# Mixer C's relative bias: from identity matmuls on TensorE to a multiplication of the probabilities on VectorE

## The chip, the cores and the metric

One Trainium2 chip, all 8 NeuronCores, one launch. The time is the device time of the slowest core in microseconds. Cores 0 to 3 each take one sample of group (ii) (noisy latents), cores 4 to 7 each take four prompts of group (i); all run the same program on other data, and no core talks to another.

## The reference, cut to what matters

Four layers. Each layer normalises the 1024 x 1024 stream, projects it, runs three attention mixers A, B and C, gates and sums their outputs, projects, and applies a squared-ReLU MLP. The change is inside mixer C, the 2-D neighbourhood attention with 8 heads of 64 and a learned relative bias:

```
bias  = rel_bias[:, dr_idx, dc_idx];  bias = where(in_win, bias, NEG)
s_lat = einsum(q, k_window) * D**-0.5 + bias
s_ctx = einsum(q, k_ctx)    * D**-0.5
p     = softmax(concat(s_lat, s_ctx));  o = p_lat @ v + p_ctx @ v_ctx
```

The bias (and the -30000 that stands for "outside the window" in columns) depends on the head, the row distance and the two columns. Rows outside the window are taken out by a separate mask of zeros and ones.

## The kernel before, in words

Five engines run five programs written out by hand; semaphores order them, and each engine works strictly in its own program order. A layer has a head (`pe_head`: A's projections), a **stream** of 216 attention steps, a merge (`pe_merge`: gates and branch projections), an output projection and an MLP. Steps 0 to 79 are mixer A, 80 to 159 mixer B, 160 to 215 mixer C (`STEPS`).

A step holds 512 score columns for each of two heads (a tile `j` of Q carries two heads on the two halves of the partitions). Mixer C has eight units (four tiles `j` times two halves `qp` of the queries) of seven steps: two on context keys, five on latent keys. The five are the **biased** steps, 40 in a layer; two of each unit's five (16 in a layer) also have a row mask (`st.mask`).

In slot `n` of the stream TensorE (`pe_stream`) issues the scores of step `n` (`pe_scores`, matmuls at L707) into one of two pairs of PSUM banks, after waiting for the exponential of step `n-2`; then a **fill**, if the slot has one (L802: two matmuls of a projection of C, in slots up to 184; L594: a part of the next layer's modulation; L792: a turned unit output); then the values (`pe_values`, L748) of step `n-3`. ScalarE (`act_stream`, `act_exp`) takes the exponential of both banks in one instruction, at L1009 without a bias operand and at L1012 with a per-partition one, into a ring `pring` of six bf16 tiles. VectorE (`dve_stream`) reads finished units, evicts the fills and masks the 16 masked steps of C (`dve_mask`, L1218: two instructions of 512 columns, bf16 probabilities times an f32 mask broadcast from `sm`). Values of a masked step wait for that.

For a biased step TensorE opens both banks with a matmul of `identb` (8 times the identity) with a window of the bias table (L702, 128 x 512 each, `start=True`), and the scores add to it. The tables of tile `j` (two heads, 1792 bf16 columns) lie in two places of `nf`, so tables 2 and 3 replace 0 and 1.

The POOL queue issues weights (`pool_weights`, L1477) and tables (`pool_bias`, L1509) in the order of `WBLK`, each weight block waiting for the last matmul of the block that held its slot of the four-slot ring. In the stream's last part that order is, in layers 0 to 2: table 2, the modulation blocks 0 to 3 of the next layer, the first gate block `("g", l, 0, 0)`, table 3. Modulation block 0 is used up in slot 188, and its slot of the ring is where `("g", l, 0, 0)` goes. In layer 3, which has no next modulation, table 3 stands behind `("g", 3, 0, 1)`, whose place is free long before. `identb` stays in use for L792.

Of the kernel before, what the change touches and what calls it, by code (L numbers as in the profile page):

```python
# [10 lines left out]
BF16 = mybir.dt.bfloat16  # L11
# [45 lines left out]
QBOFF, KBOFF, VBOFF = 16896, 20992, 22272  # L57
NP = 6
CTXW = {"A": (0, 4, 512), "B": (512, 1, 128), "C": (640, 4, 512)}
MIXES = ("A", "B", "C")  # L60

# [109 lines left out]
LAG = 3  # L171

# [200 lines left out]
def build(known):  # L373
    nc = bass.Bass("TRN2", target_bir_lowering=False)
    es = ExitStack()
    with es:
# [98 lines left out]
        ONE = tally("pool_ones")  # L475

# [10 lines left out]
        s_rb = [dsem("ld_rb0"), dsem("ld_rb1")]  # L487
# [44 lines left out]
        def ECt(h, c0, c1):  # L532
            o = h % 4 * 896
            return nf[:, :, :].rearrange("p a b -> p (a b)").bitcast(BF16)[:, o + c0: o + c1]
# [136 lines left out]
        def pe_scores(pe, l, i):  # L671
# [21 lines left out]
            cbias = mix == "C" and st.parts[0][0] < 8  # L693
            if cbias:
                if st.qp == 0 and STEPS[i - 1].parts[0][0] == 9:
                    pe.wait_ge(s_rb[st.j % 2], 16 * (2 * l + st.j // 2 + 1))
                k1, q0, _, _ = st.parts[0]
                u0 = (6 - 2 * k1 + 8 * st.qp) * 64 + q0
                for x in range(2):
                    t = ECt(2 * st.j + x, u0, u0 + 128)  # L700
                    b = bass.AP(t.tensor, t.offset, [list(t.ap[0]), [128, 2], [1, 256]])
                    pe.matmul(ps[:, 2 * (i % 2) + x, :], identb[:, :], b, start=True, stop=False)  # L702
            for kt, q0, n, o in st.parts:
                stop = not cbias or o + n == 512
                for x in range(2):
                    p = slice(64 * x, 64 * x + 64)
                    mm = pe.matmul(ps[:, 2 * (i % 2) + x, o:o + n],  # L707
                                   KT(mix, st.j, kt * 128, (kt + 1) * 128)[p, :],
                                   QT(mix, st.j, st.qp * 512 + q0, st.qp * 512 + q0 + n)[p, :], start=not cbias,
                                   stop=stop)  # L710
            mm.then_inc(SCD.sem, SCD.done((l, i)))

        def pe_values(pe, l, which):


            for i in which:
# [3 lines left out]
                if st.mask is not None:  # L720
                    pe.wait_ge(PRM.sem, PRM.at(l, i))
# [292 lines left out]

        def act_unit_square(act, l, g):
            act.wait_ge(AND.sem, AND.at("d", l, g))
            act.activation(out=rs[:, 1, :], in_=rs[:, 0, :], func=AF.Square).then_inc(SQD.sem, SQD.done(("sub", l, g)))
# [193 lines left out]
        def dve_mask(dve, l, i):  # L1211

            st = STEPS[i]
            dve.wait_ge(EXP.sem, EXP.at(l, i))
            o = smc("fm", st.mask, st.mask + 8)
            for x in range(2):
                p = pring[:, i % NP, x, :].rearrange("p (r c) -> p r c", r=8)
                mm = dve.tensor_tensor(out=p, in0=p, in1=o.unsqueeze(2).broadcast_to([128, 8, 64]), op=ALU.mult)  # L1218
            mm.then_inc(PRM.sem, PRM.done((l, i)))
# [135 lines left out]
        def dve_stream(dve, l):  # L1355
            for n in range(NS + 8):
# [3 lines left out]
                if n < NS and STEPS[n].mask is not None:  # L1360
                    dve_mask(dve, l, n)
# [141 lines left out]
        def pool_bias(pool, l, j):  # L1503

            if j >= 2:
                pool.wait_ge(SCD.sem, SCD.at(l, NA + NB + 14 * (j - 1) - 1))
            else:
                pool.wait_ge(HTD.sem, HTD.at(l, 0, 7, 1))
            pool.dma_start(out=ECt(2 * j, 0, 1792), in_=rbx_d[l, :, j * 1792:(j + 1) * 1792]).then_inc(  # L1509
                s_rb[j % 2], 16)  # L1510

        def gpsimd_program(pool):
            for i, (b, _) in enumerate(WBLK):
# [275 lines left out]
```

## Time and profile before

| what | value |
|---|---|
| runs | 2919.9, 3347.3 and 3221.23 us, median 3221.23 |
| span of the profiled execution, slowest core (3) | 2915.3 us |
| spans of the eight cores | 2907.2 to 2915.3 us, granted clock 0.996 to 0.998 |
| PE busy | 2789.2 us, 96% |
| DVE busy | 1328.3 us, 46% |
| ACT busy | 1546.0 us, 53% |
| POOL busy | 146.0 us, 5% |
| chain of waits that ended last | PE 88%, DVE 4%, issue 3%, ACT 2% |

The profile's times are microseconds from the start of the span; engines are PE (TensorE; PEld its weight loads), DVE (VectorE), ACT (ScalarE), POOL (GpSimd) and SP (the queue of stores). L702 is line 702 of the kernel. Matmuls overlap, so a sum of their durations is more than the engine's time: start-to-start distances are what a step costs. Shares over the whole span mix stages with different limits; the 75 us of mixer C in each layer are read by themselves.

### The profile page before, as it was taken

To read this page: it belongs to the slowest core of one execution; us is meant where nothing else is said; L and a number is where in the kernel's file an instruction comes from. 1 tells how busy PE (TensorE), PEld (TensorE's weight loads), DVE (VectorE), ACT (ScalarE), POOL (GpSimd) and SP (SyncE) were. 2 spreads that over 40 slices of the span, in tenths; PEclk is the share of its full clock that TensorE was granted. 3 is DMA by queue.
4 is the path that set the end of the run, shared out by engine and by line. 5 is a ranking of instruction groups with operands and counts; after the bars stand their busy time and mean duration, and the time that the engine had idled before them with its cause. 6 is when DMAs were issued, how large, how long until landed. Compare 5 with 4: busy or idle time off the path is not lost.

```text
span 2915.3 us, 57701 instructions; the slowest of 8 cores (2907.2 to 2915.3 us)
## 1 busy us (share of the span) xinstructions
PE 2789.2 (96%) x21024; PEld 1367.0 (47%) x21024; DVE 1328.3 (46%) x2263; ACT 1546.0 (53%) x1971; POOL 146.0 (5%) x282
## 2 busy tenths in 40 slices
PE   1899999999999999999999999999999999999998
PEld 0355544444455544444445554444444555444443
DVE  0665444532277444453146735445216654445312
ACT  1698862431279874253048897235206988625311
POOL 0000000000010000000000000000001000000000
PEclk9999999999999999999999999999999999999999
DMA  9375164444365544433447436344434751244432
GB/s 193 84 124 110 44 109 77 80 82 78 69 130 98 102 86 77 87 73 73 75 92 137 87 76 108 66 80 87 73 73 102 126 108 49 53 79 75 87 73 73
DMA packets 80748, 259.09 MB, mean 89 GB/s; under 512 B 21600, under 2 KB 30944, under 8 KB 61536
## 3 DMA queue, kind: packets, MB, share of 16 engines
q0 software_dynamic: 50912, 207.18, 41.2%
q1 hardware_dynamic: 29568, 48.23, 4.6%
q8 instruction: 182, 2.98, 0.4%
q14 instruction: 86, 0.70, 0.1%
HBM read 420.59 MB, written 41.94 MB: 159 GB/s over the span
## 4 chain that ended last, share of the span: by engine, by line
PE 88%; DVE 4%; issue 3%; ACT 2%; SPq 1%; DMA 1%; DVEq 0%; ACTq 0%
PE psall L886 15%; PE psall L899 15%; PE psall L832 11%; PE psall L748 9%; PE psall L707 8%; PE psall L802 7%; PE psall L842 6%; PE psall L870 4%; PE psall L642 3%; PE psall L813 2%; PE psall L702 2%; PE psall L594 1%; SPq L1541 1%; DMA xT_s<-xT 1%; PE psall L792 1%
## 5 line engine op out<-in xcount | busy, mean ns | idle before, releaser
L1012 ACT ACTIVATE pring<-psall,sm_s 128x1024 bf16<-128x1024 f32 x480 | 524.6, 1118 | 92.0 <-PE psall L707 84.9
L899 PE MATMUL psall<-arena,wring 128*128 128x512 bf16 x2048 | 452.5, 379 | 0.0
L886 PE MATMUL psall<-hT_s,wring 128*128 128x512 bf16 x2048 | 444.0, 379 | 0.0
L1009 ACT ACTIVATE pring<-psall 128x1024 bf16<-128x1024 f32 x384 | 390.4, 1024 | 50.5 <-PE psall L707 45.4
L748 PEld LDWEIGHTS psall<-arena,pring 128*128 128x128 bf16 x6912 | 346.0, 98 | 145.8 <-issue 53.2
L748 PE MATMUL psall<-arena,pring 128*128 128x65 bf16 (+1 forms) x6912 | 407.6, 203 | 6.9 <-DVE raw L1254 3.0
L832 PE MATMUL psall<-hT_s,wring 128*128 128x512 bf16 x1536 | 362.8, 379 | 0.0
L934 ACT ACTIVATE sqb<-xT_s 128x512 bf16<-128x512 f32 x144 | 89.8, 626 | 498.7 <-DVE xT_s L1401 443.7
L707 PE MATMUL psall<-arena 64*128 64x256 bf16 (+1 forms) x2560 | 339.7, 314 | 11.5 <-ACT pring L1009 6.4
L1068 ACT ACTIVATE rf<-psall,sm_s 128x512 f32<-128x512 f32 x192 | 131.9, 687 | 356.8 <-PE psall L832 356.7
L886 PEld LDWEIGHTS psall<-hT_s,wring 128*128 128x128 bf16 x2048 | 200.4, 98 | 241.8 <-issue 1.3
L899 PEld LDWEIGHTS psall<-arena,wring 128*128 128x128 bf16 x2048 | 200.4, 98 | 241.6
L1416 DVE TENSOR_TENSOR arena<-rf 128x512 bf16<-128x512 f32 x256 | 177.0, 692 | 248.6 <-ACT rf L1086 248.5
L1086 ACT ACTIVATE rf<-psall 128x512 f32<-128x512 f32 x256 | 152.6, 596 | 259.6 <-PE psall L886 255.4
L1401 DVE SCALAR_TENSOR_TENSOR xT_s<-psall,mT,xT_s 128x512 f32<-128x512 f32 x128 | 95.7, 750 | 415.3 <-PE psall L899 368.6
L802 PE MATMUL psall<-hT_s,wring 128*128 128x512 bf16 x832 | 252.8, 385 | 4.3 <-DVE arena L1333 3.4
L832 PEld LDWEIGHTS psall<-hT_s,wring 128*128 128x128 bf16 x1536 | 149.6, 98 | 178.4
L842 PE MATMUL psall<-arena,wring 128*128 128x512 bf16 x768 | 197.1, 379 | 0.0
L707 PEld LDWEIGHTS psall<-arena 64*128 64x128 bf16 x2560 | 93.3, 93 | 165.8 <-issue 119.9
L1385 DVE TENSOR_TENSOR raw<-psall,rf 128x512 f32<-128x512 f32 x128 | 88.5, 692 | 150.9 <-PE psall L842 145.5
L642 PE MATMUL psall<-hT_s,wring 128*128 128x512 bf16 x512 | 120.7, 386 | 5.3 <-ACT hT_s L951 4.4
L870 PE MATMUL psall<-arena,wring 128*128 128x512 bf16 x512 | 119.6, 379 | 0.0
(108 smaller groups left out, 2336.6 us busy)
## 6 DMA issues: line engine op xcount, KB each, us to landing
wring<-w_ff POOLq DMA_DIRECT2D x64, 1024.0 KB, 8.0
wring<-w_mod POOLq DMA_DIRECT2D x48, 1024.0 KB, 13.3
wring<-w_gb POOLq DMA_DIRECT2D x48, 768.0 KB, 6.8
wring<-w_qkv POOLq DMA_DIRECT2D x28, 1024.0 KB, 8.9
nv<-stage SPq DMA_DIRECT2D x72, 256.0 KB, 2.4
nkT<-stage SPq DMA_DIRECT2D x72, 256.0 KB, 2.2
wring<-w_o POOLq DMA_DIRECT2D x8, 1024.0 KB, 7.9
nf<-rbx POOLq DMA_DIRECT2D x16, 448.0 KB, 14.0
```

What stands on the lines that cost most here:

```text
L642: mm = pe.matmul(bank(name), wv[:, k, j * 128:(j + 1) * 128], hT[:, k, h * 512:(h + 1) * 512], start=k == 0, stop=k == 7)
L707: mm = pe.matmul(ps[:, 2 * (i % 2) + x, o:o + n], KT(mix, st.j, kt * 128, (kt + 1) * 128)[p, :], QT(mix, st.j, st.qp * 512 + q0, st.qp * 5 ...
L748: mm = pe.matmul(value_sums(mix, x, c), pring[:, i % NP, x, e:e + 128], V_and_one(mix, kt, st.j, x), start=st.first and opens, stop=st.las ...
L802: mm = pe.matmul(out, wv[:, k, j * 128:(j + 1) * 128], hT[:, k, h * 512:(h + 1) * 512], start=k == 0, stop=k == 7)
L832: i = pe.matmul(bank(("G", l, c, h, br)), gv[:, k, c % 2 * 128:(c % 2 + 1) * 128], hT[:, k, h * 512:(h + 1) * 512], start=k == 0, stop=k == 7)
L842: i = pe.matmul(bank(("B", l, c, h, br)), bv[:, k, c % 2 * 128:(c % 2 + 1) * 128], OT(br * 4 + k, h * 512, (h + 1) * 512), start=k == 0, s ...
L870: mm = pe.matmul(bank(("O", l, c, h)), wv[:, k, (c % 4) * 128:(c % 4 + 1) * 128], YT(k, h * 512, (h + 1) * 512), start=k == 0, stop=k == 7)
L886: mm = pe.matmul(bank(("F", l, j, h)), wv[:, k, j % 4 * 128:(j % 4 + 1) * 128], hT[:, k, h * 512:(h + 1) * 512], start=k == 0, stop=k == 7)
L899: mm = pe.matmul(bank(("E", l, c, h)), wv[:, j, :], arena[:, j * 1024 + h * 512:j * 1024 + (h + 1) * 512], start=j == 0, stop=j == 31)
L1009: act.activation(out=pring[:, i % NP, :, :], in_=ps[:, 2 * (i % 2):2 * (i % 2) + 2, :], func=AF.Exp, scale=0.125).then_inc(EXP.sem, EXP.do ...
L1012: act.activation(out=pring[:, i % NP, :, :], in_=ps[:, 2 * (i % 2):2 * (i % 2) + 2, :], func=AF.Exp, bias=smc("mb", st.col), scale=0.125). ...
L1416: dve.tensor_tensor(out=arena[:, j * 1024 + h * 512:j * 1024 + (h + 1) * 512], in0=rf[:, n % 4, :], in1=rf[:, n % 4, :], op=ALU.mult).then ...
```

## The change

- The two identity matmuls of each biased step are gone; all score matmuls now open and close their banks themselves.
- ScalarE takes the exponential of each table once a layer, in place (`act_table`), behind the exponentials of steps 146, 160, 170 and 192 for tables 0 to 3. It waits there for the table's DMA.
- VectorE multiplies each biased step's probabilities by the window of the exponentiated table (one instruction of 128 x 1024, all bf16), and, where the step is masked, in a second instruction by a bf16 mask. Values of all 40 biased steps wait for it.
- GpSimd spreads the four row masks to 128 x 512 bf16 once a layer (`pool_masks`), into `tmpb` and `sqb`.
- Table 2 has a place of its own and is requested with 0 and 1; table 3 takes the place of table 0 and waits for the last multiplication of tile 0 (step 173) in place of the scores of step 187. Its place in the POOL queue stays.

```diff
+TBOFF = 14496
+TABLE_AT = {146: 0, 160: 1, 170: 2, 192: 3}
+def biased(st):
+    return st.mix == "C" and st.parts[0][0] < 8
+MASKS = sorted({st.mask for st in STEPS if st.mask is not None})
...
-        def ECt(h, c0, c1):
-            o = h % 4 * 896
+        def bias_table(j):
+            if j == 2:
+                return arena[:, TBOFF:TBOFF + 1792]
+            o = (0, 1792, 0, 0)[j]
+            return nf[:, :, :].rearrange("p a b -> p (a b)").bitcast(BF16)[:, o:o + 1792]
+        def spread_mask(m):
+            return tmpb[:, m, :] if m < 2 else sqb[:, m - 2, :]
...
-            if cbias:
-                if st.qp == 0 and STEPS[i - 1].parts[0][0] == 9:
-                    pe.wait_ge(s_rb[st.j % 2], 16 * (2 * l + st.j // 2 + 1))
-                k1, q0, _, _ = st.parts[0]
-                u0 = (6 - 2 * k1 + 8 * st.qp) * 64 + q0
-                for x in range(2):
-                    t = ECt(2 * st.j + x, u0, u0 + 128)
-                    b = bass.AP(t.tensor, t.offset, [list(t.ap[0]), [128, 2], [1, 256]])
-                    pe.matmul(ps[:, 2 * (i % 2) + x, :], identb[:, :], b, start=True, stop=False)
...
-                if st.mask is not None:
+                if biased(st):
                     pe.wait_ge(PRM.sem, PRM.at(l, i))
...
+        def act_table(act, l, j):
+            act.wait_ge(s_rb[j], 16 * (l + 1))
+            act.activation(out=bias_table(j), in_=bias_table(j), func=AF.Exp).then_inc(TBE.sem, TBE.done((l, j)))
...
             for n in range(NS):
                 act_exp(act, l, n)
+                if n in TABLE_AT:
+                    act_table(act, l, TABLE_AT[n])
...
             dve.wait_ge(EXP.sem, EXP.at(l, i))
-            o = smc("fm", st.mask, st.mask + 8)
-            for x in range(2):
-                p = pring[:, i % NP, x, :].rearrange("p (r c) -> p r c", r=8)
-                mm = dve.tensor_tensor(out=p, in0=p, in1=o.unsqueeze(2).broadcast_to([128, 8, 64]), op=ALU.mult)
+            if st.qp == 0 and STEPS[i - 1].parts[0][0] == 9:
+                dve.wait_ge(TBE.sem, TBE.at(l, st.j))
+                if st.j == 0:
+                    dve.wait_ge(MSK.sem, MSK.at(l))
+            b = part_view(t[:, u0:u0 + 1], ((896, 2), (128, 2), (1, 256)))
+            p = pring[:, i % NP, :, :].rearrange("p x (a b) -> p x a b", a=2)
+            mm = dve.tensor_tensor(out=p, in0=p, in1=b, op=ALU.mult)
...
+            dve.wait_ge(PRM.sem, PRM.at("b", l, i))
+            m = part_view(spread_mask(MASKS.index(st.mask)), ((0, 2), (1, 512)))
+            dve.tensor_tensor(out=p, in0=p, in1=m, op=ALU.mult).then_inc(PRM.sem, PRM.done((l, i)))
...
         def pool_bias(pool, l, j):
-            if j >= 2:
-                pool.wait_ge(SCD.sem, SCD.at(l, NA + NB + 14 * (j - 1) - 1))
+            if j == 3:
+                pool.wait_ge(PRM.sem, PRM.at(l, NA + NB + 13))
...
+        def pool_masks(pool, l):
+            pool.wait_ge(AUX.sem, AUX.at("Q", l, "B", "q", 3, 1))
+            for m, o in enumerate(MASKS):
+                mm = pool.tensor_copy(out=spread_mask(m).rearrange("p (r c) -> p r c", r=8),
+                                      in_=smc("fm", o, o + 8).unsqueeze(2).broadcast_to([128, 8, 64]))
...
                 if b == ("q", l, "C"):
                     pool_context(pool, l, "C")
-                    pool_bias(pool, l, 0)
-                    pool_bias(pool, l, 1)
-                if b == ("g", DEPTH - 1, 0, 0) or b[0] == "mod" and l and b[2] == 0:
-                    pool_bias(pool, l if b[0] == "g" else l - 1, 2)
+                    for j in range(3):
+                        pool_bias(pool, l, j)
+                    pool_masks(pool, l)
                 if b == ("g", l, 0, 1 if l == DEPTH - 1 else 0):
                     pool_bias(pool, l, 3)
```

## Rows read from the trace of the kernel before

**Rows 1.** The page, parts 1 (busy time) and 4 (chain, shares of the span)

```profile
PE 2789.2 (96%) x21024; PEld 1367.0 (47%) x21024; DVE 1328.3 (46%) x2263; ACT 1546.0 (53%) x1971; POOL 146.0 (5%) x282
...
PE 88%; DVE 4%; issue 3%; ACT 2%; SPq 1%; DMA 1%; DVEq 0%; ACTq 0%
```

**Rows 2.** Busy time by stretch: B and C of layer 2, C of layer 3

```profile
core 3: us, PE busy (x) PEld busy (x) DVE busy (x) ACT busy (x) POOL busy (x), PEclk, DMA share, GB/s
1745.20:1783.60 38.40, 37.57 (x403) 17.44 (x402) 20.20 (x36) 27.64 (x27) 2.11 (x4) 1.00 0.45 90
1783.60:1819.70 36.10, 34.01 (x529) 17.83 (x527) 17.89 (x36) 29.98 (x30) 2.65 (x5) 1.00 0.75 129
1641.00:1745.20 104.20, 100.77 (x1201) 54.95 (x1199) 49.54 (x92) 94.02 (x98) 5.42 (x10) 1.00 0.40 82
2449.90:2488.20 38.30, 37.53 (x403) 17.42 (x402) 20.18 (x36) 27.63 (x27) 1.06 (x2) 1.00 0.25 55
2488.20:2522.70 34.50, 30.99 (x400) 14.73 (x398) 17.49 (x31) 29.97 (x30) 1.59 (x3) 1.00 0.32 61
```

**Rows 3.** ScalarE in order of time (start, us, instructions, [idle before]): B, then biased

```profile
1736.19 4.44 ACT L1012 ACTIVATE pring<-psall,sm_s 128x1024 bf16<-128x1024 f32 x4
...
1747.93 1.02 ACT L1009 ACTIVATE pring<-psall 128x1024 bf16<-128x1024 f32 x1 [0.52 <-PE psall L707]
1749.47 1.11 ACT L1012 ACTIVATE pring<-psall,sm_s 128x1024 bf16<-128x1024 f32 x1 [0.52 <-PE psall L707]
```

**Rows 4.** ScalarE in order of time, two close pairs in layer 2

```profile
1793.89 1.11 ACT L1012 ACTIVATE pring<-psall,sm_s 128x1024 bf16<-128x1024 f32 x1 [0.71 <-PE psall L707]
1794.90 1.93 ACT L1009 ACTIVATE pring<-psall 128x1024 bf16<-128x1024 f32 x2
```

**Rows 5.** Groups of instructions by line (busy us, mean ns of one), ScalarE

```profile
L1009 ACT ACTIVATE pring<-psall 128x1024 bf16<-128x1024 f32 x384 | 390.4, 1024 | 50.5 <-PE psall L707 45.4 <-issue 0.3
L982 ACT ACTIVATE tmpb<-psall 128x512 bf16<-128x512 f32 x64 | 38.2, 596 | 35.8 <-PE psall L642 34.2 <-PE psall L621 1.6
L971 ACT ACTIVATE arena<-stage 128x512 bf16<-128x512 f32 x32 | 20.1, 628 | 0.0
```

**Rows 6.** Groups of instructions by line, TensorE's bias matmuls and VectorE

```profile
L702 PE MATMUL psall<-nf,identb 128*128 128x512 bf16 x320 | 95.3, 379 | 7.8 <-ACT pring L1009 5.4 <-ACT pring L1012 2.4
...
L1218 DVE TENSOR_TENSOR pring<-pring,sm_s 128x512 bf16<-128x512 bf16 x128 | 82.6, 687 | 68.3 <-ACT pring L1012 68.3
L1251 DVE TENSOR_TENSOR raw<-psall,rr 128x768 f32<-128x768 f32 x32 | 30.6, 958 | 1.6
L1317 DVE CAST arena<-stage 128x512 bf16<-128x512 f32 x32 | 13.7, 428 | 3.3
```

**Rows 7.** The POOL queue in order of time, layer 2

```profile
1781.84 0.53 POOL L1477 DMA_DIRECT2D wring<-w_mod  x1 [12.15 <-PE psall L802]
1786.85 0.53 POOL L1477 DMA_DIRECT2D wring<-w_gb  x1 [4.48 <-PE psall L594]
1787.37 0.54 POOL L1509 DMA_DIRECT2D nf<-rbx  x1
```

**Rows 8.** Landing of table 3 (L1509), layers 0, 1, 2 and 3 in turn

```profile
DMA to landing us min/median/max: 12.6/12.6/12.6
...
DMA to landing us min/median/max: 12.9/12.9/12.9
...
DMA to landing us min/median/max: 11.4/11.4/11.4
...
DMA to landing us min/median/max: 7.0/7.0/7.0
```

**Rows 9.** Groups of instructions by line, GpSimd's largest copy

```profile
L1500 POOL COPY arena<-cones 128x16 bf16<-128x16 bf16 x4 | 1.6, 406 | 0.0
```

**Rows 10.** Layer 1: a stretch by busy time, TensorE in order of time

```profile
1091.00:1094.40 3.40, 3.40 (x43) 1.63 (x41) 0.00 (x0) 2.05 (x2) 0.53 (x1) 0.50 1.02 139
...
1092.78 1.04 PE L702 MATMUL psall<-nf,identb 128*128 128x512 bf16 x2
```

More of the change, by code:

```diff
@@ L475, in build @@
         ONE = tally("pool_ones")
+        MSK = tally("pool_masks")
+        TBE = tally("table_exp_done")
         def dsem(name):
@@ L486, in build @@
         s_cv = [dsem(f"ld_cv{m}") for m in MIXES]
-        s_rb = [dsem("ld_rb0"), dsem("ld_rb1")]
+        s_rb = [dsem("ld_rb0"), dsem("ld_rb1"), dsem("ld_rb2"), dsem("ld_rb3")]
         s_st = [dsem(f"stored{i}") for i in range(NSTG)]
@@ L692, in pe_scores @@
                     pe.wait_ge(s_ck[MIXES.index(mix)], 16 * (l + 1))
-            cbias = mix == "C" and st.parts[0][0] < 8
-            if cbias:
-                if st.qp == 0 and STEPS[i - 1].parts[0][0] == 9:
-                    pe.wait_ge(s_rb[st.j % 2], 16 * (2 * l + st.j // 2 + 1))
-                k1, q0, _, _ = st.parts[0]
-                u0 = (6 - 2 * k1 + 8 * st.qp) * 64 + q0
-                for x in range(2):
-                    t = ECt(2 * st.j + x, u0, u0 + 128)
-                    b = bass.AP(t.tensor, t.offset, [list(t.ap[0]), [128, 2], [1, 256]])
-                    pe.matmul(ps[:, 2 * (i % 2) + x, :], identb[:, :], b, start=True, stop=False)
             for kt, q0, n, o in st.parts:
-                stop = not cbias or o + n == 512
                 for x in range(2):
@@ L708, in pe_scores @@
                                    KT(mix, st.j, kt * 128, (kt + 1) * 128)[p, :],
-                                   QT(mix, st.j, st.qp * 512 + q0, st.qp * 512 + q0 + n)[p, :], start=not cbias,
-                                   stop=stop)
+                                   QT(mix, st.j, st.qp * 512 + q0, st.qp * 512 + q0 + n)[p, :], start=True, stop=True)
             mm.then_inc(SCD.sem, SCD.done((l, i)))
@@ L1214, in dve_mask @@
             dve.wait_ge(EXP.sem, EXP.at(l, i))
-            o = smc("fm", st.mask, st.mask + 8)
-            for x in range(2):
-                p = pring[:, i % NP, x, :].rearrange("p (r c) -> p r c", r=8)
-                mm = dve.tensor_tensor(out=p, in0=p, in1=o.unsqueeze(2).broadcast_to([128, 8, 64]), op=ALU.mult)
-            mm.then_inc(PRM.sem, PRM.done((l, i)))
+            if st.qp == 0 and STEPS[i - 1].parts[0][0] == 9:
+                dve.wait_ge(TBE.sem, TBE.at(l, st.j))
+                if st.j == 0:
+                    dve.wait_ge(MSK.sem, MSK.at(l))
+            k1, q0, _, _ = st.parts[0]
+            t = bias_table(st.j)
+            u0 = (6 - 2 * k1 + 8 * st.qp) * 64 + q0
+            b = part_view(t[:, u0:u0 + 1], ((896, 2), (128, 2), (1, 256)))
+            p = pring[:, i % NP, :, :].rearrange("p x (a b) -> p x a b", a=2)
+            mm = dve.tensor_tensor(out=p, in0=p, in1=b, op=ALU.mult)
+            if st.mask is None:
+                mm.then_inc(PRM.sem, PRM.done((l, i)))
+                return
+            mm.then_inc(PRM.sem, PRM.done(("b", l, i)))
+            dve.wait_ge(PRM.sem, PRM.at("b", l, i))
+            p = pring[:, i % NP, :, :]
+            m = part_view(spread_mask(MASKS.index(st.mask)), ((0, 2), (1, 512)))
+            dve.tensor_tensor(out=p, in0=p, in1=m, op=ALU.mult).then_inc(PRM.sem, PRM.done((l, i)))
         def dve_unit_mod(dve, l, mix, g):
@@ L1359, in dve_stream @@
                         dve_unit_read(dve, l, mix, g)
-                if n < NS and STEPS[n].mask is not None:
+                if n < NS and biased(STEPS[n]):
                     dve_mask(dve, l, n)
```

5 lines of the change are left out of this document (2 added, 3 removed).

## The prediction

> **What bounds the kernel now.** First the page: PE is busy 96% of the span and carries 88% of the chain [rows 1], so work taken off TensorE looks like time. But an average over stages says nothing of mixer C, the only stage that changes, so the busy times by stretch come next [rows 2]. C of layer 2 runs from 1745.2 to 1819.7 (exponential of step 160 to that of step 215), 74.5 us. I cut it in two: (a) steps 160 to 185, 38.4 us, where TensorE also has projections to fill in, and (b) steps 186 to 214, 36.1 us, where it has hardly any. PE is busy 37.6 of 38.4 and 34.0 of 36.1: C is bound by TensorE in both. ScalarE stands close behind, 27.6 and 30.0. VectorE has 20.2 and 17.9. In layer 3 the parts are 38.3 and 34.5 us. Layer 2 stands below for layers 0 to 2.
>
> Last ScalarE in order of time shows what a step costs. In B, with fill and without bias, four exponentials take 4.44 us, 1.11 us a step. In C two biased steps with a fill start 1.54 us apart, the engine idle 0.52 before each for the scores [rows 3]. So a bias costs TensorE 0.43 us; 320 matmuls [rows 6] are 40 steps a layer.
>
> **What ScalarE could do if nothing held it** decides what can be gained. Behind an L1012 the next exponential starts 1.01 us later; two L1009 in 1.93 us, the second lasting 1.02, start 0.91 apart [rows 4, 5]. (a) holds 15 L1009 and 11 L1012, 24.8 us; (b) 16 and 13, 27.7 us.
>
> **Removed.** (a) has 19 biased steps' matmuls, (b) 21 (80 in C of a layer, less two of the neighbour step I count in (a)). TensorE's part becomes 38.4 - 19 x 0.43 = 30.2 us, and 36.1 - 21 x 0.43 = 27.1 us.
>
> **Added on ScalarE: four table exponentials a layer.** None is in the trace. A column costs (1024 - 596)/512 = 0.836 ns, and 512 columns from SBUF 628 ns [rows 5], so 1792 take 0.628 + 1280 x 0.000836 = 1.70 us; the columns alone, 1.50, are the lower end.
> - Tables 0 to 2 (steps 146, 160, 170) fall where TensorE sets the pace. An exponential may end late by about 0.85 us before the scores two steps on feel it (two steps of 1.11, less 0.33 for scores, less 1.02 for itself). Each table then costs about 0.8 us; the ends are 0 and 1.70. One is in B, two in (a): (a) is 30.2 + 1.6 = 31.8 us, B 0.8 longer. ScalarE's own (a), 24.8 + 3.4 = 28.2, is below it.
> - Table 3 (step 192) falls in (b), where ScalarE is the longest: 27.7 + 1.7 = 29.4 us.
>
> **The wait that the change adds, and I think it decides.** ScalarE waits for table 3's DMA behind step 192, with the exponentials of 193 to 215 queued behind that wait, and TensorE and VectorE behind them. When can the DMA be issued? The new wait for step 173 is harmless, but its place in the POOL queue remains: in layers 0 to 2 behind the gate block, whose ring slot is free only when TensorE has used modulation block 0, in slot 188. The POOL rows show it: gate block at 1786.85 after 4.48 us idle for TensorE's L594, the table 0.52 later [rows 7]. Landing takes 12.6, 12.9 and 11.4 us there, behind two other large loads [rows 8]; mean 12.3. Before, the table was first used at step 204. After: from the end of modulation block 0 to the gate's issue some 0.7 us, 0.5 to the table's, 12.3 to landing, 13.5 in all. In the same time ScalarE needs from there to the end of step 192 six exponentials less TensorE's 0.75 us in slot 188: 4 x 0.91 + 2 x 1.01 - 0.75 = 4.9 us. It stands for 13.5 - 4.9 = 8.6 us. So (b) is 29.4 + 8.6 = 38.0 us in layers 0 to 2. In layer 3 the table is behind a gate block with an early place, issued at step 173, lands in 7.0 us [rows 8] and is there: (b) 29.4.
>
> **Added on VectorE: 56 instructions of 1024 columns in C of a layer, for 32 of 512.** Each of today's masks, with one f32 operand, takes 687 ns. 768 columns take 958, so a column at that pace is 1.06 ns and 1024 take 1.23 us, the upper end. The cast within SBUF does 512 in 428 ns, half the pace per column above a fixed part; 428 + 512 x 0.53 gives 0.70 us, the lower [rows 6]. The first shares the operation but not the operand types, the second shows that a faster pace exists. I take 0.70, since the f32 operand, the one thing that set L1218 apart from an all-16-bit instruction, is gone. The sum does not hang on the exact value: VectorE's other work in C is 38.1 less 32 x 0.65 (pairs overlap a little), 17.3 us, and 17.3 + 56 x 0.70 = 56.5 us lies under the 69.8 us that (a) and (b) now take. It would become the bound at 0.94 us each; in (a) alone, 27 instructions beside 11 us of other work, at 0.77.
>
> The Trainium skill ("VectorE: DVE Perf Modes", The perf-mode tier table) lets a two-input operation with all operands 16-bit in SBUF run at two elements a cycle and gives 1224 ns for 2048 of them; by its figures 1024 are an estimate of 0.69 us, and the sum would be the same. No row here has such an instruction.
>
> Latency on VectorE: values run three slots behind, some 2 us after the exponential, and a masked step needs 1.4 us of VectorE. That is hidden by the lag; without it each masked step would cost up to 0.7 us, 16 a layer.
>
> **GpSimd** spreads four masks. 16 columns take 406 ns [rows 9]; 32 times that is 13 us each at most, 52 us for four, at least 1.6 us. They come about slot 100 and are used in slot 164, 70 us on; the weights queued behind them serve slot 186. Cost nothing. Table 2's earlier request frees two modulation loads from their hold; nothing waited on those.
>
> **The end.** The merge's first matmuls follow the scores of 215, which wait for the exponential of 213; with ScalarE the bound they start one step less 0.35 us ahead of it: 0.6 us gained.
>
> **The clock.** In layer 1 it was at its lower level, 1.2 GHz (granted share 0.50), for 3.4 us in stretch (b), and two bias matmuls there took 1.04 us [rows 10]. That stretch gets thinner for TensorE, and has 8.6 us of standing still. A lower clock costs little while ScalarE is the bound; I charge 1.5 us a layer, 6 in all, between 0 and the rival's price below.
>
> **The sum.** Layers 0 to 2: (a) +6.6, B -0.8, (b) -1.9, end +0.6: 4.5 us gained each. Layer 3: 6.5 - 0.8 + 5.1 + 0.6 = 11.4. Together 24.9, less 6 for the clock: 19 us off a span of 2915.3. The execution itself took a few us more; it belongs with the run of 2919.9, not with the median of 3221.23, and the forecast is for executions of its kind: 2919.9 - 19 = **2901 us**, within 2% (2% is 58 us, about what a measurement can tell). Chance 0.55.
>
> **Rivals.**
> 1. Table 3 is in time. For it: the DMA engines might be less loaded, since one modulation load and table 2 went earlier; against: the issue is tied to slot 188 and even a landing of 7.0 us [rows 8] leaves 3.3 us of stand. Without any, 3 x 8.6 = 26 us more gained: 2875 us. Chance 0.17.
> 2. **VectorE is the bound (the other side).** If its multiplications run at 1.23 us, C needs 17.3 + 68.9 = 86 us in place of 74.5 (72.8 in layer 3): 12 x 3 + 13 = 49 us lost, 3 for the tables in B, and some 3 us a layer of the stand for table 3 that it can't make up: 2980 us. It decides from 0.94 us an instruction. For it: no two-source row of this trace beats 1.06 ns a column; against: the operand types. Chance 0.10.
> 3. The clock stays low through (b). TensorE's 27.1 us double to 54 in place of 36.1, for a loss of 18 us a layer (15 in layer 3) less the other gains of about 6: 12 x 3 + 10 = 46 us, 2966 us; with parts of it anything between. For it: rows 10, and a thinner stretch; against: one dip in four layers before. Chance 0.15. The Trainium skill ("TensorE: Matmul & The Clock Gate", HAM oscillation) warns that stretches of waiting between matmuls drop the clock; no row here has a stand of this length in mid-stream.
> 4. TensorE stays the bound and gets all back: 160 x 0.43 = 69 us, 2851 us. ScalarE's 27.7 us against 27.1 in (b) leaves it 0.03.
>
> **Range.** 2868 to 2950 holds the forecast with the price ends of tables (3 us a layer either way) and of landing, rival 1 and the milder half of 3. **Faster by over 2%** 0.07 (rival 4, and rival 1 with no clock loss), **slower** 0.09 (most of rival 2, the edge of 3), **within** 0.84.
>
> **What would show it.** After: L702 gone; ScalarE with 16 table exponentials of about 1.7 us; in layers 0 to 2 an idle of 7 to 10 us on ScalarE before the fourth, released by the table's DMA, none in layer 3; the multiplication at 0.70 us; (a) near 32 us, (b) near 38 and 29; clock dips in (b). I am wrong if the DMA lands before step 192, if VectorE exceeds 0.94 us, or if TensorE's idle in (b) is released by VectorE.

## The result: slower by 0.6%

The changed kernel ran in 2933.0 to 2936.2 us; against the kernel before the ratio is 1.0062 with a 95% interval of 1.0048 to 1.0076, some 18 us more. Forecast were 2901 us, 19 us less than before, and a change within 2%. The time lies in the range, but the kernel became slower where it was to become faster. Times and ratios, here and below, are of executions in which no half of the chip ran slower than the other (a fourth execution of this kernel that wasn't one took 2961.9 us), and in the first four experiments, where one half always ran slower from the merge on, they are the mean of the other half's cores, some 2913 us for the kernel before. The profiled execution has a span of 2935.1 us, 19.8 more than before, so the two traces can be set against each other without a correction.

The page of the changed kernel, busy time and chain, answers to [rows 1]:

```profile
PE 2752.3 (94%) x20704; PEld 1369.6 (47%) x20704; DVE 1392.7 (47%) x2359; ACT 1562.9 (53%) x1987; POOL 155.7 (5%) x298
...
PE 83%; DVE 6%; ACT 4%; issue 4%; DMA 3%; another core or an unknown queue 0%; DVEq 0%; SPq 0%; ACTq 0%; POOL 0%; POOLq 0%
```

The 320 bias matmuls are gone (21024 to 20704), yet PE's busy time fell by 37 us only, where 320 x 0.298 (the 95.3 us of [rows 6]) were removed: other matmuls have become longer. PE's share of the chain went from 88% to 83%, and DVE and DMA have come up. The mean granted clock fell from 0.996 to 0.977 (core 3 before, core 0 after).

The busy time by stretch answers to [rows 2], with the second part cut once more: steps 160 to 185, 186 to 192 and 193 to 214 of layer 2, and the same three of layer 3:

```profile
core 0: us, PE busy (x) PEld busy (x) DVE busy (x) ACT busy (x) POOL busy (x), PEclk, DMA share, GB/s
1760.20:1795.30 35.10, 29.93 (x360) 15.51 (x358) 25.46 (x44) 29.58 (x29) 1.06 (x2) 1.00 0.25 54
1795.30:1812.80 17.50, 7.74 (x156) 5.31 (x156) 8.03 (x14) 8.51 (x10) 1.06 (x2) 0.82 0.75 132
1812.80:1840.90 28.10, 25.88 (x330) 15.51 (x331) 19.05 (x35) 22.91 (x23) 1.59 (x3) 0.51 0.53 78
2472.50:2507.80 35.30, 29.97 (x360) 15.51 (x358) 25.23 (x43) 29.62 (x28) 1.59 (x3) 1.00 0.30 59
2507.80:2518.60 10.80, 7.76 (x108) 4.68 (x108) 8.10 (x14) 8.64 (x10) 0.00 (x0) 0.84 0.48 74
2518.60:2541.20 22.60, 16.87 (x252) 9.97 (x252) 17.90 (x31) 21.85 (x24) 0.00 (x0) 0.92 0.01 2
```

Three things are to be seen. The first part took 35.1 us, better than the 38.4 of before but not the 31.8 of the sum. The second, 17.5 us, has PE busy for 7.7 and ACT for 8.5: somebody stood still. The third ran at a granted clock of 0.51, the lower of the two levels (1.2 GHz) nearly throughout; layer 3, at 0.92, took 22.6.

The same cut over all cores gives the account; times in us, in brackets how much of it was at the lower clock:

| stretch | before | after | forecast, after less before | measured |
|---|---|---|---|---|
| layers 0 to 2, each: B | 96.9 | 98.1 | +0.8 | +1.2 |
| steps 160 to 185 | 38.3 | 35.0 | -6.6 | -3.3 |
| 186 to 192 | 8.7 (0.0) | 17.9 (11.4) | the two together: | +9.2 |
| 193 to 214 | 27.6 (0.1) | 27.5 (23.9) | +1.9, and +1.5 for the clock | -0.1 |
| 215 to the next layer | 428.2 | 428.6 | -0.6 | +0.4 |
| layer 3: B | 96.6 | 98.1 | +0.8 | +1.5 |
| steps 160 to 185 | 38.3 | 35.3 | -6.6 | -3.0 |
| 186 to 192 | 8.3 (0.0) | 10.2 (1.3) | the two together: | +1.9 |
| 193 to 214 | 26.1 (0.0) | 23.6 (7.7) | -5.1, and +1.5 for the clock | -2.5 |

Three layers at +7.4 and one at -2.1 are +20, the 19.8 between the spans. The table leaves out the end of layer 3 behind step 215 (+1.3 us) and mixer A (-1.2 us in all four layers); they cancel. The 32 stretches from step 193 to 215 of the changed kernel (8 cores, 4 layers, 22.4 to 28.7 us long) lie on a line: 22.0 us plus 0.229 us for every us at the lower clock. Layers 0 to 2 by themselves give 0.21, layer 3 by itself 0.25, so the slope doesn't come from the difference between the layers. By the line, 23.9 us of it cost 5.5 us a layer in layers 0 to 2, and 7.7 cost 1.8 in layer 3.

**What the change added**, by line, answers to [rows 5, 6] (multiplication, mask, table exponential):

```profile
L1237 DVE TENSOR_TENSOR pring<-pring,nf 128x1024 bf16<-128x1024 bf16 x120 | 81.0, 686 | 15.0 <-ACT pring L1018 9.9 <-ACT pring L1015 5.0
L1245 DVE TENSOR_TENSOR pring<-pring,tmpb 128x1024 bf16<-128x1024 bf16 x32 | 22.2, 692 | 3.3
...
L1024 ACT ACTIVATE nf<-nf 128x1792 bf16<-128x1792 bf16 x12 | 20.3, 1692 | 20.1 <-DMA nf<-rbx 20.1
```

686 and 692 ns for 0.70 us forecast, 1.69 us for 1.70. The last column is the wait: 20.1 us in three stands, 6.7 each, put down to the table's DMA. In order of time on GpSimd, VectorE, ScalarE and TensorE's scores in layer 2 it looks so:

```profile
1799.82 0.53 POOL L1503 DMA_DIRECT2D wring<-w_gb  x1 [5.18 <-PE psall L612]
1800.35 0.54 POOL L1535 DMA_DIRECT2D nf<-rbx  x1
...
1811.16 1.70 ACT L1024 ACTIVATE nf<-nf 128x1792 bf16<-128x1792 bf16 x1 [7.11 <-DMA nf<-rbx]
...
1813.88 0.69 DVE L1237 TENSOR_TENSOR pring<-pring,arena 128x1024 bf16<-128x1024 bf16 x1 [8.23 <-ACT pring L1015]
1814.13 0.61 PE L714 MATMUL psall<-arena 64*128 64x512 bf16 x2 [8.88 <-ACT pring L1015]
```

The gate block goes out, the table 0.53 us behind it as in [rows 7], and lands 10.7 us later; ScalarE has stood 7.11 us for it, VectorE 8.23 and TensorE 8.88 behind ScalarE. The scores that follow take 0.61 us in place of the 0.39 they take elsewhere: the clock is down.

**The first part.** TensorE's waits in steps 160 to 185 of layer 3:

```profile
PE psall L798 <- DVE arena L1337: 2.2, 2, 1.3
PE psall L798 <- DVE stage L1341: 1.1, 1, 1.1
PE psall L714 <- ACT pring L1018: 0.9, 1, 0.9
PE psall L714 <- ACT pring L1015: 0.8, 1, 0.8
```

L798 are the transposes that serve as fill; they wait for VectorE to copy out what stands in their PSUM bank (its eviction, L1337 or L1341). In order of time one such place in layer 3:

```profile
2479.05 0.69 DVE L1237 TENSOR_TENSOR pring<-pring,nf 128x1024 bf16<-128x1024 bf16 x1 [0.31 <-ACT pring L1018]
...
2479.84 0.69 DVE L1245 TENSOR_TENSOR pring<-pring,tmpb 128x1024 bf16<-128x1024 bf16 x1
...
2480.45 0.69 DVE L1337 CAST arena<-psall 128x512 bf16<-128x512 f32 x1
...
2481.39 0.38 PE L798 MATMUL psall<-identb,sqb 128*128 128x128 bf16 x4 [0.91 <-DVE arena L1337]
...
2482.80 1.02 ACT L1015 ACTIVATE pring<-psall 128x1024 bf16<-128x1024 f32 x1 [1.59 <-PE psall L714]
```

VectorE's order has the multiplication ahead of the eviction in every slot. The multiplication waits for its exponential, then 0.69 and 0.69 us of multiplying and masking pass, and only then comes the eviction, TensorE behind it with the next scores in its queue, and ScalarE idle 1.59 us for these. VectorE is 72% busy there and no bound by its work; it is late by its order.

### The profile page after: what moved, and what is told of

It reads as the page before. It is cut to its first block, busy times and chain, and to the rows that moved or that the text cites. A ratio compares the mean times of both kernels' runs of the same rounds, so it can differ in the third digit from the quotient of the medians.

```text
span 2935.1 us, 57469 instructions; the slowest of 8 cores (2929.1 to 2935.1 us)
## 1 busy us (share of the span) xinstructions
PE 2752.3 (94%) x20704; PEld 1369.6 (47%) x20704; DVE 1392.7 (47%) x2359; ACT 1562.9 (53%) x1987; POOL 155.7 (5%) x298
## 4 chain that ended last, share of the span: by engine, by line
PE 83%; DVE 6%; ACT 4%; issue 4%; DMA 3%; another core or an unknown queue 0%; DVEq 0%; SPq 0%; ACTq 0%; POOL 0%; POOLq 0%
PE psall L905 15%; PE psall L892 15%; PE psall L838 11%; PE psall L754 9%; PE psall L714 7%; PE psall L848 6%; PE psall L808 5%; PE psall L876 4%; PE psall L660 3%; PE psall L819 2%; ACT pring L1015 2%; DMA xT_s<-xT 2%; ACT pring L1018 1%; PE psall L612 1%; DMA nf<-rbx 1%
## 5 line engine op out<-in xcount | busy, mean ns | idle before, releaser
L754 PEld LDWEIGHTS psall<-arena,pring 128*128 128x128 bf16 x6912 | 357.9, 100 | 159.8 <-issue 69.0
L754 PE MATMUL psall<-arena,pring 128*128 128x65 bf16 (+1 forms) x6912 | 421.0, 207 | 11.3 <-DVE raw L1280 4.4
L1015 ACT ACTIVATE pring<-psall 128x1024 bf16<-128x1024 f32 x384 | 391.3, 1024 | 55.4 <-PE psall L714 49.4
L714 PE MATMUL psall<-arena 64*128 64x256 bf16 (+1 forms) x2560 | 354.9, 327 | 53.1 <-ACT pring L1015 38.8
```

The costliest lines, as they stand in the source:

```text
L714: mm = pe.matmul(ps[:, 2 * (i % 2) + x, o:o + n], KT(mix, st.j, kt * 128, (kt + 1) * 128)[p, :], QT(mix, st.j, st.qp * 512 + q0, st.qp * 5 ...
L754: mm = pe.matmul(value_sums(mix, x, c), pring[:, i % NP, x, e:e + 128], V_and_one(mix, kt, st.j, x), start=st.first and opens, stop=st.las ...
L1015: act.activation(out=pring[:, i % NP, :, :], in_=ps[:, 2 * (i % 2):2 * (i % 2) + 2, :], func=AF.Exp, scale=0.125).then_inc(EXP.sem, EXP.do ...
```

## The experiments

Diffs are against the changed kernel where nothing else is said. Theories W and C, which several expectations name, are explained in the first.

**Is it the stand, and does the stand take the clock down?** Table 3 requested behind an earlier modulation block.

```
-                if b == ("g", l, 0, 1 if l == DEPTH - 1 else 0):
+                if l == DEPTH - 1 and b == ("g", l, 0, 1):
...
+                if b[0] == "mod" and l and b[2] == 2:
+                    pool_bias(pool, l - 1, 3)
```

> Table 3 requested before the modulation block 3 of the next layer in place of behind the first gate block (layers 0 to 2), nothing else. Theory W (the wait for table 3 is the loss, and TensorE's clock falls because of it): the 7 us stand of ScalarE goes, the long low-clock stretches go with it, part (b) of C falls from 45 us to the 33 us of layer 3: 3 x 12 = 36 us less, 2900 us. Theory C (the thin stretch itself drops the clock, wait or no wait): only the stand goes, low-clock stretches of tens of us stay in (b): 2936 - 21 = 2915 us. If neither counts: 2936.

Some 2907 us, 0.998 of before, halfway between what the two theories give. The stretches decide between them. The stand is gone and steps 186 to 192 went from 17.9 to 11.5 us, 6.4 a layer. Layer 2, the three parts by busy time:

```profile
1746.30:1781.40 35.10, 29.91 (x360) 15.50 (x358) 25.48 (x44) 29.59 (x29) 1.59 (x3) 1.00 0.30 67
1781.40:1793.20 11.80, 10.21 (x146) 6.55 (x148) 7.85 (x14) 8.83 (x10) 0.53 (x1) 0.59 0.91 152
1793.20:1821.50 28.30, 26.98 (x344) 16.08 (x345) 19.12 (x36) 22.96 (x24) 1.59 (x3) 0.51 0.49 87
```

The wait is confirmed as worth 19 us in three layers. The lower clock stays, 22.0 us of steps 193 to 214, so it doesn't need the stand. The trace of the changed kernel says the same: in 17 of 24 cases (8 cores, layers 0 to 2) the clock had already fallen once before ScalarE began to stand, in layer 0 of core 0 for instance at 372.9 us, 2 us behind the start of step 186 and 8 us ahead of the stand.

**The matmuls back, without the bias.** Two 128x512 identity matmuls ahead of the scores of each biased step, their result overwritten.

```
+            if biased(st):
+                for x in range(2):
+                    pe.matmul(ps[:, 2 * (i % 2) + x, :], identb[:, :], KT(mix, st.j, 0, 512), start=True, stop=True)
```

> The changed kernel with two 128 x 512 identity matmuls put back in each biased step, on keys, into the banks that the scores then overwrite: TensorE's load is that of before, all else is the changed kernel. Theory C: the clock stays at its upper level apart from the wait for table 3; what the 160 matmul pairs cost is then seen without it: at most 69 us more if TensorE sets the pace everywhere, but 15 us or less if the clock's fall had eaten the gain: 2940 to 2950 us. Theory W: the clock still falls at the wait, and the time is 2936 + 4 x 10 = 2976 us or more.

Some 2954 us, more than theory C gave and less than theory W. Steps 160 to 185 rose to 39.9, the price of these matmuls. Layer 2, steps 186 to 192 and 193 to 214:

```profile
1806.10:1822.80 16.70, 10.63 (x168) 5.81 (x168) 6.95 (x13) 8.83 (x9) 1.06 (x2) 0.99 0.79 139
1822.80:1853.00 30.20, 27.28 (x362) 13.33 (x363) 19.35 (x36) 22.90 (x24) 1.59 (x3) 0.83 0.45 80
```

With the stand still there (17.3 us for the first of them), the lower clock shrank from 23.9 to 6.7 us of the last part, and this took 28.4 us on the mean, 0.9 more than in the changed kernel, which has some 32 matmuls fewer in it. That is the missing gain in one pair of numbers: in this part the change swapped matmuls for a lower clock at nearly the same price. The 6.7 us that are left, for 0.1 in the kernel before, have the stand ahead of them; so it may take the clock down too, for a smaller part.

**VectorE's order.** The multiplication issued behind the slot's fills and evictions.

```
-                if n < NS and biased(STEPS[n]):
-                    dve_mask(dve, l, n)
...
+                if n < NS and biased(STEPS[n]):
+                    dve_mask(dve, l, n)
```

> VectorE's program in the stream with the multiplication of step n behind the fills of slot n in place of ahead of them. Theory V (evictions wait in VectorE's order behind a multiplication that waits for the exponential, and TensorE's turned outputs wait for the bank): (a) falls from 35 us to 32, TensorE's waits at the transposing matmuls go: 2936 - 4 x 3 = 2924 us. If (a) is long for another reason (the table exponentials): 2936 within 3 us.

Some 2914 us, the time of the kernel before. Steps 160 to 185 went from 35.0 to 31.7 us, in layer 3 from 35.3 to 32.0: the 31.8 of the prediction's sum. The first part of layer 2 by busy time, and TensorE's waits in it:

```profile
1756.20:1788.00 31.80, 29.50 (x360) 15.49 (x358) 25.18 (x44) 29.56 (x29) 1.06 (x2) 1.00 0.27 59
...
PE psall L714 <- ACT pring L1018: 0.9, 1, 0.9
PE psall L714 <- ACT pring L1015: 0.8, 1, 0.8
PE psall L798 <- issue: 0.2, 1, 0.2
```

No engine does less; the transposes' waits for VectorE are gone. ScalarE is now busy 29.6 and TensorE 29.5 of the 31.8 us, so neither has much to give alone.

**Without the tables' exponentials and ScalarE's waits for them.** The probabilities are multiplied by themselves, so this kernel leaves the bias out. VectorE waits for a table's DMA in ScalarE's place, at the table's first use (step 204 for table 3).

```
-                if n in TABLE_AT:
-                    act_table(act, l, TABLE_AT[n])
...
-            mm = dve.tensor_tensor(out=p, in0=p, in1=b, op=ALU.mult)
+            mm = dve.tensor_tensor(out=p, in0=p, in1=p, op=ALU.mult)
```

> No table exponentials and no wait of ScalarE for a table; VectorE multiplies the probabilities by themselves in place of the table (same size and type), so the bias is left out. Theory W: 21 us of stand and about 16 us of table exponentials go, and the clock's fall with the stand: 2936 - 37 - 15 = 2884 us. Theory C: (b) is still thin, low-clock stretches stay: 2899 us. If the table exponentials in (a) cost nothing: 2909 us.

Some 2887 us. B 97.1 (98.1 with its table), steps 160 to 185 32.8 (35.0 with two): a table costs 1.0 to 1.1 us where TensorE sets the pace, not 0.8. Steps 186 to 192 and 193 to 214 of layer 2:

```profile
1767.80:1776.60 8.80, 6.38 (x125) 4.34 (x126) 6.87 (x13) 6.75 (x8) 1.05 (x2) 1.00 0.85 130
1776.60:1801.10 24.50, 20.52 (x366) 13.28 (x364) 20.39 (x38) 21.77 (x24) 1.59 (x3) 0.90 0.74 137
```

No stand anywhere, and still 8.9 us of the last part at the lower clock on the mean of these cores. On the core shown it fell at 1796.1 us, behind 19.6 us of the last part in which TensorE was busy for 16.2 and never waited longer than 0.8. The time is near theory W's 2884, but the clock didn't stay up as W has it. Nor did it fall as far as with the early table, which has no stand either and 22.0 us at the lower clock: without the table exponentials TensorE lost less of its clock, and why wasn't looked into further.

**Both repairs together** (table early, fills first), on another chip than the four above.

> Both single edits together: table 3 requested early, fills ahead of the multiplication on VectorE. If the two are independent, their gains add: 6.4 us in (b) of layers 0 to 2, and 3.3 us in (a) of all four: 19 + 13 = 32 us less than the changed kernel, about 15 us or 0.5% below the kernel before. The low clock in (b) stays (theory C), 20 us and more of each layer's (b).

2896.7 to 2900.5 us, 0.9927 (0.9909 to 0.9945) of before, 21 us where 15 were expected. The repairs do a little more than add up: 31.7 and 10.2 us for the first two parts, 27.1 (21.0 at the lower clock) for the third. The second had 11.5 us with the early table alone, so VectorE's order costs 1.3 us there too once the stand doesn't hide it (and 0.7 in layer 3, 10.2 us to 9.4).

**One filler ahead of the scores of every step of C from 186 on**, on top of both repairs.

```
+            if mix == "C" and i >= 186:
+                pe.matmul(ps[:, 2 * (i % 2), :], identb[:, :], KT(mix, st.j, 0, 512), start=True, stop=True)
```

> The run before plus work that serves nothing: one 128 x 512 identity matmul ahead of the scores of each step from 186 on, 30 a layer, 0.22 us each at the full clock, into a bank that the scores overwrite. Theory C (the thin stretch keeps TensorE's clock low, and that sets (b)'s pace): the clock stays up, steps 193 to 215 fall from 27 to 23 us in spite of the added work, 4 x 4 = 16 us less than the run before. If the low clock costs nothing: no change or 26 us more.

2896.8 to 2897.8 us, 0.9921 (0.9903 to 0.9939). The clock is up (0.997; 1.0 us at the lower level) and steps 193 to 214 took 25.4 us in place of 27.1, with 30 matmuls a layer more. The clock did as expected, but instead of 16 us the whole gained 2, less than the two intervals can tell apart: the fillers cost nearly what the clock gave back.

**Two fillers in the biased steps from 186 on**, on top of both repairs.

> As the run before, but two such matmuls in the biased steps from 186 on alone: TensorE's load in (b) as in the kernel before the change. Theory C: clock up, but TensorE is then as full as before the change: steps 193 to 215 take 25 to 27 us, (a) 31.7: within 5 us of the run without fillers.

2908.0 to 2909.8 us, 0.9961 (0.9945 to 0.9976): 27.1 us in steps 193 to 214 at the upper clock. 44 fillers a layer cost what the lower clock had, and the whole is 10 us above the run without fillers, where 5 were expected at most.

**Half and half**: tiles 0 and 1 by multiplication, tiles 2 and 3 by bias matmuls as before, both repairs.

```
-TABLE_AT = {146: 0, 160: 1, 170: 2, 192: 3}
+TABLE_AT = {146: 0, 160: 1}
...
+            cbias = biased(st) and st.j >= 2
...
+                    pe.matmul(ps[:, 2 * (i % 2) + x, :], identb[:, :], b, start=True, stop=False)
```

> The bias of tiles 0 and 1 by multiplication, that of tiles 2 and 3 by identity matmuls as before the change (raw tables, no table exponential for them); fills ahead of the multiplication and table 3 early as in the run before. (a) takes 31 us (one table exponential fewer), (b) the 35 to 36 us of the kernel before at the upper clock, B 1 us more: (6.9 - 1) x 4 = 24 us below the kernel before the change, ratio 0.992. If VectorE's lateness or the clock counts in (b) even so: 0.996.

2902.7 to 2905.6 us, 0.9946 (0.9929 to 0.9964). Steps 160 to 185 took 30.7, the least of all; 193 to 214 took 28.3 with the clock up (1.0 us at the lower level). Steps 186 to 214 come to 38.4 us, over the forecast 35 to 36 and over the 36.4 of the kernel before; why wasn't looked into, and the time lies between the two that were expected.

**Fillers where TensorE waits anyway**: two in four of seven slots, behind the slot's scores and ahead of its values, into a bank that is free (TensorE waits for that in the first slot of the four), on top of both repairs.

```
+                if n >= 189 and (n - 189) % 7 < 4 and n < 216:
...
+                    for _ in range(2):
+                        pe.matmul(ps[:, 7 - g % 2, :], identb[:, :], KT("C", STEPS[n].j, 0, 512), start=True, stop=True)
```

> Early table and fills first (as e5_early_and_fills), and in steps 189 to 215 of every layer two 128x512 identity matmuls in four of every seven slots, put behind the scores of the step ahead and in front of its values, where TensorE otherwise waits. Theory that the thin stretch lowers the clock and that the place of the filler decides its cost: the granted clock stays at 1.00 through steps 186 to 215, and since the scores are not delayed, the stretch 193 to 215 comes to about 23 to 24 us a layer, against 27.1 without fillers and 25.4 with one ahead of the scores of each step; in all some 2885 to 2892 us, 0.989 of before. Rival, that a filler costs its 0.22 us wherever it stands, or holds the values back: 25.5 us or more in that stretch, 2897 us or more, no better than 0.992 of before.

2897.7 to 2905.1 us, 0.9947 (0.9925 to 0.9970). A miss: steps 193 to 214 took 26.3 us, 4.4 of them at the lower clock, on the mean of all cores. On a core where the clock was up throughout they took 25.8:

```profile
1773.00:1798.80 25.80, 23.01 (x360) 13.41 (x357) 18.32 (x35) 22.65 (x23) 1.59 (x3) 1.00 0.64 100
```

A filler behind the scores is not free; it stands ahead of values and fills in TensorE's order. That is the expectation's rival, and 25.8 us with the clock up bears it out. On other cores the clock fell as well; which of the two costs more wasn't separated.

**One filler ahead of the scores in the biased steps alone**, on top of both repairs. The recorded text calls these steps masked; the edit has all 22 biased steps of a layer from 186 on, as its count says.

```
+            if biased(st) and i >= 186:
+                pe.matmul(ps[:, 2 * (i % 2), :], identb[:, :], KT(mix, st.j, 0, 512), start=True, stop=True)
```

> Early table and fills first (as e5_early_and_fills), and one 128x512 identity matmul ahead of the scores of the masked steps alone from step 186 on, about 22 in a layer instead of the 30 of e6_one_filler. If a little more TensorE work is enough to keep the granted clock up, it is 0.995 or more and the stretch 193 to 215 takes 24 to 25 us a layer; 2893 to 2896 us, 0.991 of before. If the unmasked steps' share is needed, the clock falls for 10 us or more in that stretch, which then takes 25.5 to 26.5 us; 2898 to 2903 us, 0.993 of before.

2886.7 to 2890.6 us apart from one run of 2904.5, 0.9911 (0.9882 to 0.9940): the lowest ratio, 26 us below the kernel before. Its interval overlaps those of the last experiments with both repairs, so that it is the fastest isn't shown by whole times. The stretches are clearer: steps 193 to 214 took 24.3 us (0.9 at the lower clock) in place of 27.1 (21.0) without fillers, on the mean, and the earlier parts agree within 0.3 us. The trace of one core of each shows the lower clock against 16 fillers. Without (both repairs), steps 186 to 192 and 193 to 214 of layer 2, and TensorE's work in the latter by line and form (mean ns of one behind the busy time):

```profile
1770.70:1780.30 9.60, 7.91 (x156) 5.40 (x156) 7.79 (x14) 8.33 (x10) 0.53 (x1) 1.00 1.01 159
1780.30:1808.60 28.30, 26.01 (x329) 15.59 (x330) 19.41 (x37) 23.01 (x24) 1.59 (x3) 0.52 0.56 101
...
L754 PE MATMUL psall<-arena,pring 128*128 128x65 bf16 x165 | 12.2, 243 | 0.0
L714 PE MATMUL psall<-arena 64*128 64x256 bf16 x60 | 9.1, 403 | 0.9 <-ACT pring L1018 0.6 <-ACT pring L1015 0.2
L714 PE MATMUL psall<-arena 64*128 64x512 bf16 x12 | 3.7, 603 | 1.5 <-ACT pring L1015 1.5
```

With one filler in each biased step (L712; the scores are L716 here, the values L756):

```profile
1761.70:1771.80 10.10, 8.23 (x150) 5.22 (x150) 7.77 (x15) 8.65 (x10) 0.53 (x1) 1.00 0.96 138
1771.80:1795.50 23.70, 21.90 (x363) 12.52 (x360) 18.67 (x36) 22.37 (x23) 1.59 (x3) 1.00 0.66 113
...
L756 PE MATMUL psall<-arena,pring 128*128 128x65 bf16 x179 | 8.9, 194 | 0.0
L716 PE MATMUL psall<-arena 64*128 64x256 bf16 x64 | 6.3, 274 | 0.0
L712 PE MATMUL psall<-arena,identb 128*128 128x512 bf16 x16 | 6.0, 377 | 1.5 <-ACT pring L1020 0.8 <-ACT pring L1017 0.6
```

Ahead of the fall (at 1781.3 us) TensorE was busy 7.9 of 9.6 us in the first row, its longest wait 1.1 us, and then waited 1.5 us for an exponential. Then scores went from 0.274 to 0.403 us and values from 0.194 to 0.243, and the stretch from 23.7 to 28.3, though the faster one does more. ScalarE is 22.4 of 23.7 busy: this is near the bound that the sum had in mind.

**The changed kernel beside these two, on their chip.**

> The changed kernel once more, to stand beside these two on one chip. If its slowdown belongs to the kernel and not to a chip: 2933 to 2937 us, 1.005 to 1.007 of before, granted clock 0.977, with the stretch 193 to 215 of layers 0 to 2 at about 27.5 us, most of it at the lower clock. If it belonged to the chip: within 0.2% of before, or a clock of 0.99 and up.

2930.5 to 2935.6 us, 1.0055 (1.0035 to 1.0075), 26.8 us in steps 193 to 214 of layers 0 to 2, 20.7 at the lower clock. The slowdown belongs to the kernel.

**The filler alone, no repair.**

> The changed kernel with one thing added: a 128x512 identity matmul ahead of the scores of each masked step from 186 on, about 22 in a layer. Table 3 and the order on VectorE stay as the change has them. Theory that the lower clock of steps 193 to 215 costs about 3.5 us a layer in layers 0 to 2 (and 1.6 in layer 3) beside the stand: the stand of 6 to 8 us stays, steps 160 to 185 stay at 35.0, steps 193 to 215 go from 27.5 to about 24 us, and the whole is 2920 to 2926 us, 1.001 to 1.003 of before. Rival, that the clock costs nothing while ScalarE is the bound there: steps 193 to 215 stay at 27 us or more, and the time at 2933 us or above. Second rival, that the stand by itself keeps the clock low whatever follows: granted clock 0.98, 2930 us.

2931.2 to 2935.1 us, 1.0047 (1.0032 to 1.0062), against 1.0062 without: about 4 us where 9 to 15 were expected, and less than the two intervals can tell apart. By the whole time the two rivals (2933 us or above, 2930 us) did better than the theory. Steps 186 to 192 and 193 to 214 of layer 2:

```profile
1791.30:1810.50 19.20, 9.24 (x162) 5.65 (x162) 7.86 (x14) 8.75 (x10) 1.06 (x2) 0.90 0.71 121
1810.50:1835.70 25.20, 22.64 (x345) 12.59 (x346) 18.48 (x35) 22.46 (x23) 1.59 (x3) 0.87 0.50 87
```

The last part went from 27.5 to 25.5 us on the mean, with 7.1 at the lower clock in place of 23.9; the earlier parts gave back 0.6 of these 2 us. So the clock does cost time beside the stand, and with the stand ahead some of the lower clock stays (0.9 us without it, with the same fillers): theory and second rival are each true in part.

## Why the prediction was wrong

**Sizes of the added work: right.** Multiplication 0.69 us against 0.70, mask 0.69, table 1.69 against 1.70, GpSimd's spreading 0.62 us each, far under its upper end of 13 us and hidden. The choice of 0.70 against 1.23 us rested on the operand types, and they decided. By the figures of the Trainium skill ("VectorE: DVE Perf Modes", The perf-mode tier table) the prediction's estimate was 0.69 us there; the trace agrees with 686 ns. Rival 2 is out: it needed 0.94 us, and in the rows of the changed kernel above VectorE is busiest in the last part of layer 3, 17.9 of 22.6 us.

**The stand: right in kind, somewhat over in size.** It came in layers 0 to 2 before the fourth table, released by its DMA, and not in layer 3: 6.7 us against 8.6, mostly since the table landed in 10.3 to 11.3 us, 10.8 on the mean of the three layers, for the 12.3 of the sum. 1.9 x 3 = 6 us in favour. Rival 1 is out.

**"That is hidden by the lag": the step that failed in steps 160 to 185.** The prediction asked who waits for the product of the multiplication (the values, three slots on), and found slack. It didn't ask what is queued behind the multiplication on VectorE: the evictions, and with them the banks of TensorE's fills. 35.0 in place of 31.8 us, 3.2 x 4 = 13 us. With the order turned round, 31.7 were measured. That this is the sum's 31.8 is in part luck: its term for the two tables was 1.6 us and they were measured at 2.2, so another term was over by as much.

**"I charge 1.5 us a layer": the step that failed in steps 186 to 214.** The price came from the one dip of before [rows 10], the argument was that a lower clock costs little while ScalarE is the bound. At the lower clock ScalarE isn't the bound: PE was busy 25.9 of 28.1 us and ScalarE idle for scores. 5.5 us a layer in layers 0 to 2 and 1.8 in layer 3, 18 in all for 6 charged, 12 over. The mild end of rival 3 is thus what happened, in a milder form than its doubling of 27.1 to 54 us: matmuls of these shapes last 1.25 to 1.57 times as long at half the clock (243 to 194 ns, 603 to 384), not twice. (For layer 3 the rival's own figures, 34.5 - 21 x 0.43 doubled, give a loss of 16 us and not 15.) The Trainium skill ("TensorE: Matmul & The Clock Gate", A second HAM failure mode: psum-queue depth-cycling) describes a kernel whose TensorE paused only shortly but often between its groups, and whose clock went up and down. The trace of the kernel with both repairs agrees in that the clock fell with no wait longer than 1.5 us ahead of it; here it then stayed down, 0.52 over 28.3 us, TensorE 26.01 of them busy. The prediction had named both the thinner stretch and the stand as grounds for a lower clock; the early table showed that the first is enough.

**ScalarE's unhindered pace for steps 186 to 214: too low.** 29.4 us was forecast for layer 3; 33.8 came, 31.7 without the 2.1 us that its lower clock (9.0 us in the two parts) is worth by the line. The close pairs of [rows 4] are the best case, and the sum takes them for every step. On core 0 ScalarE still waited for scores in layer 3's two parts, 2.5 us in two waits, and TensorE 1.7 us for an eviction:

```profile
ACT pring L1015 <- PE psall L714: 2.5, 2, 2.0
...
PE psall L798 <- DVE arena L1337: 1.7, 1, 1.7
```

So 0.7 of the 2.3 us is the order on VectorE once more (steps 186 to 192 of layer 3 went from 10.2 to 9.4 with the fills first). If the other layers lost the same, which only layer 3 shows without a stand in it, the term was short by 2.3 x 4 = 9 us. Two small terms were short as well: "0.6 us gained" at the end of each layer (0.4 lost in layers 0 to 2, 1.3 in layer 3, 5 us in all) and B (1.2 to 1.5 lost for 0.8, 2 us).

**The balance.** Forecast -19, measured +20: 39 us. 13 (order on VectorE), 12 (clock), 9 (pace), 5 (end), 2 (B), less 6 (stand) and 1 (mixer A, not in the forecast) are 34. The 5 left lie in steps 186 to 192 of layers 0 to 2, where 11.4 us ran at the lower clock before and during the stand and where the order on VectorE costs more than in layer 3 (1.3 us without the stand); how they divide is open, no run took either alone.

**The range and the chances.** The range reached up to 2950 us because rival 3 had been priced, and it held the time by luck as much: the clock brought 12 of the 39 us, and for the order on VectorE, the pace and the end, 27 us together, it had no room of their own. What made the kernel slower were terms that had been put at nothing or at their best case.

## What to carry to other kernels

When an instruction with a wait is put ahead of others on an engine, count what is queued behind it there, as much as who needs its result: moving the multiplication behind the evictions was worth 3.3 us a layer and cost no work. When work comes off TensorE in a stretch where it is not far ahead of another engine, look at the granted clock of that stretch afterwards; here the freed time went into a lower clock, and with both repairs 22 unused matmuls of 0.38 us a layer took the stretch from 27.1 to 24.3 us, though the whole times don't yet tell the two apart. And a table that is used earlier has to be requested earlier: the change moved the use and left the place in the queue.

## What the runs showed of the hardware

- The clock fell with no stand on TensorE: after 9.6 us in which it was busy for 7.9 and two waits of 1.1 and 1.5 us, to 0.52 over the next 28.3 us, in which PE was busy for 26.0 with small matmuls (both repairs, layer 2). With an unused matmul of 512 columns ahead of each biased step's scores the same stretch had 1.00 on the core shown, and 0.9 us at the lower level on the mean of cores and layers 0 to 2.
- At the lower level a 128x65 values matmul took 243 ns for 194, a 64x256 scores matmul 403 for 274, a 64x512 one 603 for 384. The stretch as a whole lost 0.23 us per us at the lower clock.
- An unused matmul is not paid at its duration: 22 more a layer (two a biased step against one) cost 3.5 us, 0.16 us each for 0.377 us of duration.
- VectorE multiplied 1024 bf16 columns in 686 ns though one operand was read as overlapping rows ((896, 2), (128, 2), (1, 256)), and in 692 ns with the mask repeated by a stride of zero.
